# First stage of a hybrid decoder step: x in four pieces, 1 / rms applied to z, tables between groups

## The chip, the cores and the metric

One core of a Trainium2 chip. The metric is device microseconds of one execution; three runs of the kernel before are shown. TensorE (PE; its weight loads PEld), VectorE (DVE), ScalarE (ACT), GpSimd (POOL) and SyncE (SP) run side by side, tied by semaphores; POOL, SP and ACT issue the DMAs.

## The reference

One step of a two-layer decoder for 256 prompt rows and 8 x 8 sample rows, T = 320 columns in all. The first stage, `block_even_in`, computes

```
y = x * rsqrt(mean(x * x) + 1e-6) * g          # per row, g per feature, D = 2048
z = y @ w_in_even                              # 2048 x 13312
```

and, from columns of z, a gated unit, a 31-tap depthwise convolution, a layer norm, a SiLU, a pointwise 1024 x 1024 product and gates. It also expands relative-bias tables for the attention of later stages, writes k and v rows, and copies old cache rows to the outputs. Since 1 / rms is one number per row of x, x * g can be multiplied by w first and z scaled after.

## The kernel before, in words

**The projection** (`Proj`, lines 221 to 441) works on 26 groups of 512 columns of w. Each group has four quarters of 512 features, and a quarter is split into a rounded part `hi` (ACT, `make_hi`) and the rest `lo` (DVE, line 427). TensorE makes 32 matmuls with hi against xh and xl, the two parts of x (line 322, the hi pass), then 16 with lo against xh (line 328, the lo pass). A finished group leaves four PSUM banks as z (line 390 on ACT, or 439 on DVE where `scale` is given), is stored, and in groups with `rc` is also transposed back to rows (343) and copied out (398). TensorE's next group needs each bank's z read; SP loads a weight quarter (295) when its buffer is freed; hi of quarter q needs the hi pass of q - 2. The semaphore `hi_used` starts at 2 and counts hi passes.

**The list of segments** (530 to 535) names the groups: GLU is groups 0 to 3, GB 4, GB2 5, GA 6, GA2 7, Q 8 to 13, K0 to K6 14 to 20, K7 21 and 22, K8 23 and 24, K9 25. Dictionaries hang work of the convolution ahead of a segment or beside each quarter of it, on each engine (646, 719, 805). One tap is 16 DVE instructions (764 to 770), one after each lo in Q.

**The opening** is in program order on each engine. SP loads identity, x, gains, the one-hot tables and then weights, each quarter after `freed`, which TensorE raises at the start of `proj.pe` (304 to 307). TensorE transposes 16 tiles of x (654 to 659), sums squares (209), makes 19 table products in two banks (664 to 670) and only then starts the projection. DVE copies tiles (725), squares, and with the root from ACT normalises and splits x (198, 195). ACT evacuates each table by itself and stores it (617 to 623), then takes the root and the hi parts (214, 218).

**POOL's queue** issues in order: history rows and taps, the raw x, the pointwise weights, the tables expanded along diagonals (582, 583), then 100 copies of cache rows. `send(groups)` issues four copies per group, each after

```python
pool.wait_ge(proj.hi_used, 4 * g + q + 3)
```

Between them stand the convolution's own transfers: the gated unit's inputs (586, 587), the store of the result to mt (595) after the pointwise product, a wait for that store, and two gate loads (599) for which ACT's exponential (640 to 644) waits.

Of the kernel before, what the change touches and what calls it, by code (L numbers as in the profile page):

```python
# [220 lines left out]
class Proj:  # L221
# [78 lines left out]
    def pe(self, pe, quarter_wait=None, before=None, inside=None, each=None):  # L300


# [4 lines left out]
        pe.sem_inc(self.hi_used, 2)  # L307
        for i, n, src, dst, rc, g0, r0 in self.segments():
# [103 lines left out]
    def dve(self, dve, before=None, beside=None, ahead=None, each=None):  # L412
# [5 lines left out]
        for seg in self.segments():  # L418
# [25 lines left out]
def table_jobs(k):  # L444


    jobs, c = [], 0
    for g in range(NG):
        jobs.append(([(slice(g * NH, (g + 1) * NH), c, 0, FW)], NH, FW, k.tab_a[g]))
        c += FW  # L450
    jobs.append(([(slice(0, CH), c, 0, FW)], CH, FW, k.tab_c))
    c += FW
    for i in range(NQ):
        parts = []
        for g in range(NG):
            parts.append((slice(g * NH, (g + 1) * NH), c, g * P, P))
            c += P
        for g in range(NG):
            parts.append((slice(g * NH, (g + 1) * NH), c, NG * P + g * NQ, NQ))
            c += NQ  # L460
        jobs.append((parts, NH, SA, k.tab_sa[i]))
    for dst, width in ((k.tab_hc, HC), (k.tab_hw, HWC)):
        for o in range(0, width, 512):
            n = min(512, width - o)
            jobs.append(([(slice(0, CH), c + o, 0, n)], CH, n, dst[:, o:o + n]))
        c += width
    return jobs, c
# [13 lines left out]
def block_even_in(nc, k):  # L481
# [5 lines left out]
    with k.scope():  # L487
# [5 lines left out]
        xT, xl = k.sb_and_lo("xT1", [P, KT, T])  # L493
        xh = k.sb("xh1", [P, KT, T], F32R)
        gcol = k.sb("gcol1", [P, KT])
        jobs, ncols = table_jobs(k)
# [3 lines left out]
        relb = k.sb("relb", [NBUCK + 1, NG * NH])  # L500
# [3 lines left out]
        tab = y[0:CH, :, :].rearrange("p c t -> p (c t)")[:, 0:1024].rearrange("p (s n) -> p s n", s=2)  # L504
# [9 lines left out]
        x_loaded, g_loaded, tab_loaded, xt_stored = (k.sem(n) for n in ("x_loaded", "g1_loaded", "tab_loaded", "xt_stored"))  # L514
        consts_loaded, consts_set = k.sem("consts_loaded"), k.sem("consts_set")
        turned, xT_ready = k.sem("x_turned"), k.sem("xT_ready")
# [10 lines left out]
        norm = Norm(k, "1", xT, xT, gcol, nbank, hi=xh, lo=xl)  # L527

        GLU, GB, GB2, GA, GA2, Q, K0, K1, K2, K3, K4, K5, K6, K7, K8, K9 = range(16)
        proj = Proj(k, "1", k.w_in_even, xh, xl, banks,  # L530
                    [(4, Z_A, Z_A, None), (1, Z_GB, Z_GB, None), (1, Z_GB + GW, Z_GB + GW, None), (1, Z_GA, Z_GA, None),
                     (1, Z_GA + GW, Z_GA + GW, None), (6, 0, 0, None)]
                    + [(1, QKV + n * GW, QKV + n * GW, n * GW) for n in range(7)]
                    + [(n, QKV + g * GW, QKV + g * GW, g * GW) for g, n in ((7, 2), (9, 2), (11, 1))],
                    zt=k.zt, rows=k.kv, row_banks=rbanks)
        with nc.Block() as block:
            @block.sync
            def _(sp):
                sp.dma_start(k.ident[:, :], k.c_ident).then_inc(consts_loaded, 16)
                sp.dma_start(xrow[:, 0:2, :], k.x_prompt.rearrange("(t p) n -> p t n", p=P)).then_inc(x_loaded, 16)  # L540
                sp.dma_start(xrow[0:NS, 2, :], k.x_sample).then_inc(x_loaded, 16)
                sp.dma_start(gcol[:, :], k.norm_even).then_inc(g_loaded, 16)
                sp.dma_start(onehot, k.c_onehot).then_inc(tab_loaded, 16)
                sp.dma_start(relb[0:NBUCK, :], k.rel_bias).then_inc(tab_loaded, 16)
                proj.sync(sp)
# [4 lines left out]
            def _(pool):  # L550
# [3 lines left out]
                link(pool.memset(relb[NBUCK:NBUCK + 1, :], 1.0))  # L554
                pool.memset(up[:, :, 0:H], 0.0).then_inc(padded, 1)
                for i in range(2):
# [4 lines left out]
                pool.wait_ge(xT_ready, KT)  # L561
                pool.dma_start(k.xt.rearrange("(k p) t -> p k t", p=P), xT[:, :, :]).then_inc(xt_stored, 16)
                pool.wait_ge(tab_done, len(jobs))
                pool.dma_start(pw[:, :, :], k.conv_pw_w.rearrange("(c p) n -> p c n", p=P)).then_inc(pw_in, 16)
                for b in range(NB):
                    pool.dma_start(k.out_conv_s[b, 0:H - NQ, :], k.state_b_conv[b, NQ:H, :]).then_inc(s_copied, 16)
# [13 lines left out]
                for i in range(2):  # L580
                    pool.wait_ge(tab_stored[i], 16 * len(jobs[i::2]))
                pool.dma_start(k.toe_a.rearrange("g h p n -> (g h) p n"), dram_ap(k.tab_a, P - 1, [(FW, NG * NH), (-1, P), (1, NP)])).then_inc(toe_stored, 16)
                pool.dma_start(k.toe_c, dram_ap(k.tab_c, P - 1, [(FW, CH), (-1, P), (1, NP)])).then_inc(toe_stored, 16)
# [4 lines left out]
                sent += send((4, 5, 6, 7))  # L588
# [4 lines left out]
                sent += send(range(8, 20))  # L593
# [2084 lines left out]
```

## Time and profile before

| what | us |
|---|---|
| three runs | 2610.41, 2613.99, 2611.34 |
| median | 2611.34 |
| span of the profiled execution | 2613.9 |
| profiled execution's own time (the run that fits the span) | 2613.99 |
| PE busy | 2340.0 (90%) |
| PE weight loads busy | 2091.2 (80%) |
| DVE busy | 1241.1 (47%) |
| ACT busy | 771.1 (30%) |
| POOL busy | 340.8 (13%) |

Busy shares are averages over six stages; the first one ends at about 935 us, and it is the one changed. A busy PE is not PE at its peak, since matmuls are pipelined. The granted clock is given as a share of full speed.

### The profile page before, as it was taken

The page shows a single profiled execution, that of the slowest core. Times are in us where ns is not written, and L with a number is a line of the kernel's source. Part 1 is how long each engine was busy: PE and PEld are TensorE (multiplying, and loading weights), DVE is VectorE, ACT ScalarE, POOL GpSimd, SP SyncE. Part 2 cuts the span into 40 slices and gives each one's busy share as a digit, 9 for nine tenths or more (in the row PEclk, how much of TensorE's full clock was granted, in tenths as well). Part 3 has the DMA queues.
Part 4 walks back from the last instruction along what each step waited for, and adds up shares of the span by engine and source line. Part 5 has one row for each costly group of instructions (what it writes and reads, how often), then busy time and mean ns, then how long its engine had stood idle before and what let it go on. Part 6 is the DMA issues. An engine that isn't in the chain of part 4 may idle for free. (4 is left out here: it accounts for less than half of the span.)

```text
span 2613.9 us, 49665 instructions
## 1 busy us (share of the span) xinstructions
PE 2340.0 (90%) x18794; PEld 2091.2 (80%) x18794; DVE 1241.1 (47%) x2259; ACT 771.1 (30%) x1144; POOL 340.8 (13%) x560
## 2 busy tenths in 40 slices
PE   7699999988999958999599999976999999877597
PEld 3699999988889936767499999974888888666497
DVE  2435599943536514434255337720334434427443
ACT  1433333333323312222133223311333333214233
POOL 0100100000000012222035011003000000003022
PEclk8899999999999979999899999997999999859799
DMA  4999989977759879999787999976654554323496
GB/s 118 326 316 325 310 292 311 315 249 248 269 227 332 307 266 350 396 393 397 272 326 272 341 337 369 324 259 161 208 197 161 174 180 143 128 85 114 152 341 209
DMA packets 246793, 686.11 MB, mean 262 GB/s; under 512 B 33701, under 2 KB 67021, under 8 KB 243259
## 3 DMA queue, kind: packets, MB, share of 16 engines
q1 hardware_dynamic: 194380, 397.65, 44.2%
q0 software_dynamic: 25680, 250.05, 26.7%
q10 hardware_dynamic: 26624, 36.91, 4.0%
q8 instruction: 75, 1.23, 0.2%
q14 instruction: 34, 0.28, 0.0%
HBM read 631.32 MB, written 250.80 MB: 337 GB/s over the span
## 5 line engine op out<-in xcount | busy, mean ns | idle before, releaser
L427 DVE TENSOR_TENSOR w_lo<-w,w_hi 128x2048 fp32r<-128x2048 f32 x180 | 419.1, 2337 | 266.0 <-ACT w_hi L365 252.2
L365 ACT CAST w_hi<-w 128x2048 fp32r<-128x2048 f32 x176 | 335.1, 1907 | 678.0 <-PE zb L322 258.3
L322 PE MATMUL zb<-xh,w_hi 128*128 128x320 f32 x1664 | 493.4, 310 | 23.9 <-ACT w_hi L361 20.6
L322 PE MATMUL zb<-xT_lo,w_hi 128*128 128x320 f32 x1664 | 491.2, 309 | 0.0
L322 PEld LDWEIGHTS zb<-xh,w_hi 128*128 128x128 f32 x1664 | 313.8, 189 | 25.2 <-ACT w_hi L361 20.7
L322 PEld LDWEIGHTS zb<-xT_lo,w_hi 128*128 128x128 f32 x1664 | 313.9, 189 | 0.2
L328 PE MATMUL zb<-xh,w_lo 128*128 128x320 f32 x1664 | 266.1, 312 | 15.5 <-DVE w_lo L427 15.5
L328 PEld LDWEIGHTS zb<-xh,w_lo 128*128 128x128 f32 x1664 | 252.5, 191 | 16.5 <-DVE w_lo L427 16.5
L1989 PE MATMUL hb<-xtc,cmp_w 128*128 128x254 f32 x1024 | 252.0, 383 | 0.7 <-ACT xtc L1920 0.7
L322 PE MATMUL zc<-xh,w_hi 128*128 128x320 f32 x704 | 208.4, 311 | 1.5 <-DVE xT L434 1.4
L322 PE MATMUL zc<-xl,w_hi 128*128 128x320 f32 x704 | 207.7, 310 | 0.0
L1989 PEld LDWEIGHTS hb<-xtc,cmp_w 128*128 128x128 f32 x1024 | 182.3, 191 | 22.1 <-issue 3.8
L1032 PE MATMUL kps<-ident,ka 128*128 128x128 f32 x832 | 138.2, 292 | 17.0 <-DMA ka<-in_cache_a_kv 17.0
L1920 ACT COPY xtc<-xrb 128x512 f32<-128x512 f32 x128 | 74.9, 585 | 250.3 <-PE xrb L1979 250.3
L576 POOL DMA_DIRECT2D out<-in_cache_a_kv x100 | 49.9, 499 | 720.2 <-PE zb L322 720.2
L1003 DVE COPY ktt<-kps 128x512 f32<-128x512 f32 x104 | 71.9, 692 | 147.3 <-PE kps L1032 147.3
L1032 PEld LDWEIGHTS kps<-ident,ka 128*128 128x128 f32 x832 | 91.6, 145 | 57.7 <-issue 39.7
L322 PEld LDWEIGHTS zc<-xh,w_hi 128*128 128x128 f32 x704 | 132.7, 189 | 2.1 <-issue 1.9
L322 PEld LDWEIGHTS zc<-xl,w_hi 128*128 128x128 f32 x704 | 132.6, 188 | 0.1
L328 PE MATMUL zc<-xh,w_lo 128*128 128x320 f32 x704 | 112.5, 313 | 3.3 <-DVE w_lo L427 3.3
L1003 ACT COPY ktt<-kps 128x512 f32<-128x512 f32 x104 | 60.9, 586 | 178.7 <-PE kps L1032 178.7
L328 PEld LDWEIGHTS zc<-xh,w_lo 128*128 128x128 f32 x704 | 106.9, 191 | 3.6 <-DVE w_lo L427 3.6
(413 smaller groups left out, 3480.5 us busy)
## 6 DMA issues: line engine op xcount, KB each, us to landing
out<-in_cache_a_kv POOLq DMA_DIRECT2D x144, 960.0 KB, 6.8
w<-in_w_in_even SPq DMA_DIRECT2D x104, 1024.0 KB, 7.9
ka<-in_cache_a_kv SPq DMA_DIRECT2D x24, 2048.0 KB, 19.3
va<-in_cache_a_kv SPq DMA_DIRECT2D x24, 2048.0 KB, 22.8
w<-in_w_in_odd SPq DMA_DIRECT2D x44, 1024.0 KB, 8.0
sel<-in_cache_c_kv SPq DMA_DIRECT2D x128, 256.0 KB, 5.1
out<-in_cache_a_kv POOLq DMA_DIRECT2D x32, 1008.0 KB, 6.7
raw<-in_cache_c_kv SPq DMA_DIRECT2D x120, 256.0 KB, 4.0
```

What stands on the lines that cost most here:

```text
L322: ins = pe.matmul(self.banks[c][:, 0:T], self.hi[:, q % 2, j, c * P:(c + 1) * P], x[:, q * self.kq + j, :], start=(q == 0 and j == 0 and m ...
L328: ins = pe.matmul(self.banks[c][:, 0:T], self.lo[:, q, j, c * P:(c + 1) * P], self.xh[:, q * self.kq + j, :], start=False, stop=(q == self ...
L365: act.copy(self.hi[:, q % 2, :, :], self.wt[:, q % 4, :, :]).then_inc(self.hi_ready, 1)
L427: dve.tensor_tensor(self.lo[:, q, :, :], self.wt[:, q, :, :], self.hi[:, q % 2, :, :], ALU.subtract).then_inc(self.lo_ready, 1)
L576: pool.dma_start(*pieces[sent + n]).then_inc(copied, 16)
L1003: copy(ktt[:, q % 2, :], kps[q % 2][:, :]).then_inc(sem, 1)
L1032: ins = pe.transpose(kps[q % 2][:, j * P:(j + 1) * P], kt[g][:, r, h * HD:(h + 1) * HD], k.ident[:, :])
L1920: act.copy(xt[:, 2 * kv:2 * kv + 2, :, chunks:chunks + 2 * n].rearrange("p g l (u n) -> p u (g l) n", n=n), xr[:, :].rearrange("p (u c n) ...
L1989: ins = pe.matmul(hb[i][:, 0:CG * NCS], cmp.w1[:, i, l, :], xt[:, 2 * i:2 * i + 2, l % CS, l // CS:l // CS + NCS], start=(l == 0), stop=(l ...
```

## The change

x is loaded in four pieces of 512 features between the four quarters of group 0's weights, and the projection is opened (its buffers freed) before anything else. Eight tiles of x are transposed ahead of group 0, four after its first quarter, four after its second. From each transposed tile in PSUM, ACT writes xh = x * g rounded, DVE writes xl = x * g - xh, and one of them copies raw x for the store to DRAM. ACT squares the rows of x with a sum along the row, the root is put on a diagonal and spread by three small matmuls after the last quarter, and z is multiplied by it on DVE. The 19 table jobs become five rounds of up to four, each job on 32 partitions of a bank, and stand ahead of groups 4, 5 and 6. Q has three taps a group in place of four, so the convolution ends one segment later. New semaphores are left out here.

```diff
@@ Proj
+    def open(self, pe):
         for q in range(self.nq - 1):
             pe.sem_inc(self.freed[q], 1)
         pe.sem_inc(self.tile_done, 4)
         pe.sem_inc(self.hi_used, 2)
...
+                    if thrice and i == thrice[0] and q < 3:
+                        thrice[1](it * 3 + q)
@@ block_even_in
-        GLU, GB, GB2, GA, GA2, Q, K0, K1, K2, K3, K4, K5, K6, K7, K8, K9 = range(16)
+        FIRST, GLU, GB, GB2, GA, GA2, Q, K0, K1, K2, K3, K4, K5, K6, K7, K8, K9, K10 = range(18)
         proj = Proj(k, "1", k.w_in_even, xh, xl, banks,
-                    [(4, Z_A, Z_A, None), ...
+                    [(1, Z_A, Z_A, None), (3, Z_A + GW, Z_A + GW, None), ...
-                    + [(1, QKV + n * GW, QKV + n * GW, n * GW) for n in range(7)]
-                    + [(n, QKV + g * GW, QKV + g * GW, g * GW) for g, n in ((7, 2), (9, 2), (11, 1))],
-                    zt=k.zt, rows=k.kv, row_banks=rbanks)
+                    + [(1, QKV + n * GW, QKV + n * GW, n * GW) for n in range(8)]
+                    + [(n, QKV + g * GW, QKV + g * GW, g * GW) for g, n in ((8, 2), (10, 1), (11, 1))],
+                    zt=k.zt, rows=k.kv, row_banks=rbanks, scale=rx[:, :])
@@ SP
+                load_x(0)
+                proj.sync(sp, lambda q: load_x(q) if q else None)
@@ POOL
+                for c in range(4):
+                    pool.wait_ge(raw_act, 2 * c + 2)
+                    pool.wait_ge(raw_dve, 2 * c + 2)
+                    pool.dma_start(k.xt[c * 512:(c + 1) * 512, :]..., y[:, c % 2 * 4:c % 2 * 4 + 4, :]).then_inc(xt_stored[c], 16)
+                pool.dma_start(onehot, k.c_onehot).then_inc(tab_loaded, 16)
...
-                sent += send((4, 5, 6, 7))
+                sent += send((4, 5, 6))
+                pool.wait_ge(tab_done, len(rounds))
+                pool.dma_start(pw[:, :, :], ...)
...
+                sent += send((7,))
                 pool.wait_ge(c_evac, 4)
...
-                sent += send(range(8, 20))
+                sent += send(range(8, 22))
                 pool.wait_ge(o_ready, KB)
                 pool.dma_start(k.mt[NH * HD:, :]..., y[:, :, :]).then_inc(o_stored, 16)
                 pool.wait_ge(o_stored, 16)
                 for buf, z in ((u, Z_GA), (y[:, :, :], Z_GB)):
                     pool.dma_start(buf, k.zt[z:z + WB, :]...).then_inc(gate_in, 16)
-                sent += send((20, 21, 22))
+                sent += send((22, 23, 24))
@@ ACT
+                def x_chunk(c):
+                    if c >= 2:
+                        act.wait_ge(xt_stored[c - 2], 16)
+                    for t in range(4 * c, 4 * c + 4):
+                        act.wait_ge(turned, t + 1)
+                        if t % 2:
+                            act.copy(y[:, t % 8, :], tbanks[t % 4][:, 0:T]).then_inc(raw_act, 1)
+                        act.activation(xh[:, t, :], tbanks[t % 4][:, 0:T], ACT.Copy, scale=gcol[:, t:t + 1]).then_inc(x_hi, 1)
+                def squares():
+                    for c in range(4):
+                        for j, m in enumerate(sizes):
+                            act.activation(xrow[0:m, j, ...], xrow[0:m, j, ...], ACT.Square,
+                                           accum_out=sums[0:m, j, c:c + 1]).then_inc(sq_done, 1)
...
-                proj.act(act, {GB2: glu_exp, K3: deviation, K4: silu_exps, K7: lambda e: gate_exps(e, 0), K8: lambda e: gate_exps(e, 1)})
+                proj.act(act, {GB: lambda e: tables(e, (0, 1)), GB2: second_gates, GA: lambda e: tables(e, (4,)),
+                               K4: deviation, K5: silu_exps, K8: lambda e: gate_exps(e, 0), K9: lambda e: gate_exps(e, 1)}, ahead=beside_first)
@@ PE
+                turn_x(0)
+                turn_x(1)
+                proj.pe(pe, lambda e, q: e.wait_ge(x_ready, 4 * q + 4),
+                        {GB: lambda e: tables(e, (0, 1)), GB2: lambda e: tables(e, (2, 3)), GA: history_and_last,
+                         Q: new_rows, K3: sum_y, K4: sum_var, K7: pointwise}, inside=beside_first, opened=True)
@@ DVE
-                proj.dve(dve, {GB: history, GA2: spread_u, Q: first_tap, K1: last_taps, K2: centre, K3: scale, K6: pointwise},
-                         {GB2: lambda n: glu(n), GA: lambda n: glu(n + 4), Q: lambda n: tap(n + 1), K0: lambda n: tap(n + 25),
-                          K4: lambda n: silu(n), K5: lambda n: silu(n + 4), K7: lambda n: gate(0, n), K8: lambda n: gate(1, n)})
+                proj.dve(dve, {GA: history, GA2: spread_u, Q: first_tap, K3: centre, K4: scale, K7: pointwise},
+                         {FIRST: root_of_x, GB2: lambda n: glu(n), GA: lambda n: glu(n + 4), K0: lambda n: tap(n + 19),
+                          K1: lambda n: tap(n + 23), K2: lambda n: tap(n + 27), K5: lambda n: silu(n), K6: lambda n: silu(n + 4),
+                          K8: lambda n: gate(0, n), K9: lambda n: gate(1, n), K10: lambda n: gate(1, n + 4)}, ahead=x_chunk, thrice=(Q, lambda n: tap(n + 1)))
```

After the change FIRST is group 0, GLU 1 to 3, GB to Q as before, K0 to K7 are groups 14 to 21, K8 is 22 and 23, K9 24, K10 25.

## Rows read from the trace of the kernel before

**Rows 1.** Windows: us, busy PE, PEld, DVE, ACT, POOL (instructions), PEclk, DMA share, GB/s.
```profile
44.00:46.00 2.00, 1.70 (x6) 0.20 (x4) 0.00 (x0) 0.94 (x3) 0.00 (x0) 1.00 0.03 6
48.00:50.00 2.00, 2.00 (x17) 1.26 (x16) 0.00 (x0) 0.74 (x2) 0.00 (x0) 0.50 0.08 19
60.00:80.00 20.00, 6.48 (x12) 1.25 (x10) 9.50 (x18) 8.55 (x17) 7.50 (x11) 0.50 0.69 254
100.00:120.00 20.00, 20.00 (x139) 20.00 (x138) 4.58 (x2) 6.29 (x7) 0.00 (x0) 1.00 0.82 288
```

**Rows 2.** Order of time, ACT: start, us, instruction, idle before it and what ended it.
```profile
115.94 0.96 ACT L390 COPY z<-zb 128x320 f32<-128x320 f32 x2 [1.54 <-PE zb L328]
...
117.64 0.43 ACT L390 COPY z<-zb 128x320 f32<-128x320 f32 x1 [0.16 <-PE zb L328]
...
144.10 0.96 ACT L390 COPY z<-zb 128x320 f32<-128x320 f32 x2 [5.77 <-PE zb L328]
...
521.65 0.96 ACT L390 COPY z<-zb 128x320 f32<-128x320 f32 x2 [5.73 <-PE zb L328]
...
524.58 1.54 ACT L398 COPY rows<-rb 128x512 f32<-128x512 f32 x3 [0.80 <-PE rb L343]
...
554.96 0.96 ACT L390 COPY z<-zb 128x320 f32<-128x320 f32 x2 [5.73 <-PE zb L328]
...
601.63 1.28 ACT L633 ACT_TABLE_LOAD   x1 [2.07 <-issue]
...
774.96 2.34 ACT L644 ACTIVATE xrow<-xrow 128x2560 f32<-128x2560 f32 x1 [1.31 <-issue]
```

**Rows 3.** Order of time, all engines, opening.
```profile
16.25 14.71 PE L658 MATMUL zb<-ident,xrow 128*128 128x128 f32 x48 [16.25 <-DMA xrow<-in_x_sample]
...
85.77 1.89 ACT L361 CAST w_hi<-w 128x2048 fp32r<-128x2048 f32 x1
...
87.72 0.63 PE L322 MATMUL zb<-xh,w_hi 128*128 128x320 f32 x1 [20.63 <-ACT w_hi L361]
...
88.42 0.47 PE L322 MATMUL zb<-xh,w_hi 128*128 128x320 f32 x1
...
88.69 0.47 PE L322 MATMUL zb<-xT_lo,w_hi 128*128 128x320 f32 x1
...
91.19 0.31 PE L322 MATMUL zb<-xT_lo,w_hi 128*128 128x320 f32 x1
```

**Rows 4.** Waits of SyncE's queue: who waited for whom, us, times, longest.
```profile
SPq L295 <- PEq L305: 61.5, 1, 61.5
```

**Rows 5.** DMA of 0 to 20 us: GB/s in 40 slices; one load, KB, us to landing.
```profile
GB/s 0 0 0 3 128 213 131 295 410 442 377 459 360 459 311 344 328 311 270 303 262 238 229 166 235 240 123 214 149 270 314 527 158 9 118 414 118 0 119 358
...
xrow<-in_x_sample SPq DMA_DIRECT2D x1, 512.0 KB, 14.2
```

**Rows 6.** Line 439 (third stage): ns min/median/max, first and last start.
```profile
L439 DVE TENSOR_TENSOR z<-zc,rs x44: 491/492/493, 1448.0 to 1749.7; 128x320 f32<-128x320 f32 x44
```

**Rows 7.** Order of time: weight loads of two consecutive 512-column table passes.
```profile
59.17 0.15 PEld L669 LDWEIGHTS rb<-wide,relb 33*16 33x16 f32 x1 [0.71 <-issue]
...
60.03 0.13 PEld L669 LDWEIGHTS rb<-wide,relb 33*16 33x16 f32 x1 [0.72 <-ACT y L621]
```

**Rows 8.** Order of time, POOL: store of mt, second gate load.
```profile
741.33 0.94 POOL L595 DMA_DIRECT2D mt<-y  x1 [40.26 <-DVE y L798]
...
748.06 0.88 POOL L599 DMA_DIRECT2D y<-zt  x1
```

**Rows 9.** DMA issues of 735 to 775 us: KB, us to landing.
```profile
y<-zt POOLq DMA_DIRECT2D x1, 1280.0 KB, 11.7
```

**Rows 10.** DMA issues of 60 to 110 us.
```profile
toe_c<-tab_c POOLq DMA_DIRECT2D x1, 2048.0 KB, 40.1
```

**Rows 11.** Order of time, DVE: two consecutive lo's with a tap between.
```profile
493.23 2.38 DVE L427 TENSOR_TENSOR w_lo<-w,w_hi 128x2048 fp32r<-128x2048 f32 x1
...
500.17 2.38 DVE L427 TENSOR_TENSOR w_lo<-w,w_hi 128x2048 fp32r<-128x2048 f32 x1
```

More of the change, by code:

```diff
@@ L307, in pe @@
         pe.sem_inc(self.hi_used, 2)
+    def pe(self, pe, quarter_wait=None, before=None, inside=None, each=None, opened=False):
+        if not opened:
+            self.open(pe)
         for i, n, src, dst, rc, g0, r0 in self.segments():
@@ L410, in act, with dve @@
                 group(n - 1, seg, False, (lambda q: each(n - 1, q)) if each else lambda q: None)
-    def dve(self, dve, before=None, beside=None, ahead=None, each=None):
+    def dve(self, dve, before=None, beside=None, ahead=None, each=None, thrice=None):
         if self.residual is not None:
@@ L644, in gate_exps, with beside_first, second_gates @@
                     act.activation(e, (u, y[:, :, :])[i], ACT.Exp, scale=-1.0).then_inc(gate_exp, 1)
-                proj.act(act, {GB2: glu_exp, K3: deviation, K4: silu_exps, K7: lambda e: gate_exps(e, 0), K8: lambda e: gate_exps(e, 1)})
+                def beside_first(q):
+                    if q < 3:
+                        x_chunk(q + 1)
+                    else:
+                        squares()
+                def second_gates(act):
+                    tables(act, (2, 3))
+                    glu_exp(act)
@@ L647, in _ @@
+                proj.act(act, {GB: lambda e: tables(e, (0, 1)), GB2: second_gates, GA: lambda e: tables(e, (4,)),
+                               K4: deviation, K5: silu_exps, K8: lambda e: gate_exps(e, 0), K9: lambda e: gate_exps(e, 1)}, ahead=beside_first)
                 for i in range(2):
-                    act.wait_ge(tab_stored[i], 16 * len(jobs[i::2]))
+                    act.wait_ge(tab_stored[i], 16 * sum(len(r) for r in rounds[i::2]))
             @block.tensor
             def _(pe):
+                proj.open(pe)
@@ L662, in _, with turn_x @@
-                pe.wait_ge(tab_loaded, 32)
-                def tables(pe):
-                    for n, (parts, m, width, dst) in enumerate(jobs):
+                def turn_x(c):
+                    pe.wait_ge(xc_loaded[c], 32)
+                    for t in range(4 * c, 4 * c + 4):
+                        if t >= 4:
+                            pe.wait_ge(x_ready, t - 3)
+                            pe.wait_ge(raw_act, (t - 3) // 2)
+                            pe.wait_ge(raw_dve, (t - 2) // 2)
+                        for j, m in enumerate(sizes):
+                            ins = pe.transpose(tbanks[t % 4][:, j * P:j * P + m], xrow[0:m, j, t * P:(t + 1) * P], k.ident[0:m, 0:m])
+                        ins.then_inc(turned, 1)
@@ new lines, in spread_root, with beside_first @@
+                def spread_root(pe):
+                    pe.wait_ge(diag_ready, 3)
+                    pe.wait_ge(x_ready, KT)
+                    pe.wait_ge(raw_act, KT // 2)
+                    pe.wait_ge(raw_dve, KT // 2)
+                    for j, m in enumerate(sizes):
+                        ins = pe.matmul(nbank[:, j * P:j * P + m], k.ones[0:m, :], diag[0:m, j, 0:m], start=True, stop=True)
+                    ins.then_inc(rx_done, 1)
+                def beside_first(q):
+                    if q < 2:
+                        turn_x(q + 2)
+                    if q == 3:
+                        spread_root(pe)
@@ L666, in tables @@
+                def tables(pe, some):
+                    pe.wait_ge(consts_set, 4)
+                    pe.wait_ge(tab_loaded, 16 * (NG + 2))
+                    for n in some:
                         if n >= 2:
                             pe.wait_ge(tab_evac, n - 1)
-                        for heads, c, o, w in parts:
-                            ins = pe.matmul(rbanks[n % 2][0:m, o:o + w], relb[:, heads], onehot[:, c:c + w], start=True, stop=True)
+                        for j, (parts, m, width, dst) in enumerate(rounds[n]):
+                            for rows, c, o, w in parts:
+                                ins = pe.matmul(rbanks[n % 2][32 * j:32 * (j + 1), o:o + w], relb[:, rows, :], onehot[:, c:c + w], start=True, stop=True)
@@ L673, in history @@
                     pe.wait_ge(h_in, 32)
-                    pe.wait_ge(tab_evac, len(jobs))
+                    pe.wait_ge(tab_evac, len(rounds))
                     for c in range(KB):
@@ L757, in first_tap @@
                     for i in range(2):
-                        dve.wait_ge(tab_stored[i], 16 * len(jobs[i::2]))
+                        dve.wait_ge(tab_stored[i], 16 * sum(len(r) for r in rounds[i::2]))
                     for j in range(2):
```

176 lines of the change are left out of this document (105 added, 71 removed).

## The prediction

> **What bounds the kernel now.** I read the stretches of time first, then the waits, then the order of time inside the opening, and last the ends of the 26 weight groups. Apart from breaks that the convolution puts in, TensorE is the bound of the first stage once it runs: 100 to 120 us is full [rows 1], and one group takes 144.10 - 115.94 = 28.16 us from its first evacuated tile to the next [rows 2], 192 matmuls at 0.147 us. The opening is the exception. From 60 to 80 us TensorE does 6.48 us of work [rows 1], and its first projection matmul starts at 87.72 after 20.63 us of waiting for a split weight quarter [rows 3]. Nothing was being fetched meanwhile: SyncE's queue held the first weight quarter 61.5 us for the semaphore that TensorE raises only when it gets to the projection [rows 4]. So the opening is a chain (x landed, transposed, squared, tables, root, normalised, split), one engine at a time. The last tile of group 0 is evacuated from 117.64 on [rows 2], so group 1 has TensorE from about 117.5.
>
> The profiled span is 2613.9 us, which fits the run of 2613.99; the median shown is 2611.34, 2.6 lower. I make the sum against the span and take 2.6 off. Some 5 us, 0.2%, is what a measurement of this kernel can tell from no change.
>
> **A. The opening: -63.5 us.** Removed: the table load ahead of the weights, the normalising pass, the 32 passes of the sum of squares on TensorE, and all table work before group 0. Weights are freed at once, so SyncE issues x piece 0, quarter 0, x piece 1, quarter 1 and so on. The first ten half-microseconds of the opening moved 0.81 MB, later ones some 330 GB/s [rows 5]; identity, gains and x piece 0 are 0.73 MB, so piece 0 is there at about 6 us. Piece 1 comes after 2.43 MB, at about 9.9 us. 16 tiles took 14.71 us to transpose, 0.92 each [rows 3], so eight tiles end at 13.6 and group 0 begins near 14. ACT (0.43 us a copy from PSUM [rows 2], two operations at odd tiles) and DVE (0.49 [rows 6], two at even ones) take about that long per tile and follow one tile behind. Group 0 holds 28.16 us of matmuls and the other eight tiles, 7.4 us: 49.5. Each restart at the low clock costs 1.5 us, as at 87.72: matmuls start 0.27 apart instead of 0.147 for 3.3 us [rows 3]; between one and three of those give 51 to 54. The squares on ACT (12 at about 0.51, the price of a 128x512 copy, one third of 1.54, plus a table load of 1.28 [rows 2]) start when the last quarter is split, about 41, and with root and diagonal end near 51, beside quarter 3. Then the spread of the root, its copy and the first multiplied tile add 2.3 us. Group 1 starts between 53 and 56.5; if the transposes run faster between matmuls it is 50. I take 54: 117.5 - 54 = 63.5. Bounds -67 to -59.
>
> The writing of raw x to DRAM gates x pieces 2 and 3 on ACT and DVE. It is one 0.66 MB store each, issued 10 us ahead of need; I charge nothing. If it landed after 20 us, group 0 would slip by up to 5.
>
> **B. Tables between groups: +18.5 us.** The 19 jobs become five rounds with the same matmul columns, 1536 + 1632 + 1632 + 2048 + 542 = 7390, now on TensorE's path ahead of groups 4, 5 and 6. A 512-column pass takes 0.86 us at the low clock [rows 7] and each matmul makes two, so 7390 columns take 12.4 us at the full clock. Ahead of group 6 TensorE also waits for three small evacuations before the history transposes: 1.2 us. The clock is the open part. In the trace it was granted 1.00 at 44 us and 0.50 at 48, while tables kept TensorE 100% busy [rows 1]. If the 5.3 and 6.2 us stretches lose it as that one did, about 4 us in, they and the groups behind pay 1.3 + 2.2 + 2 x 1.5 = 6.5; if not, nothing. I take 5. The 19 evacuations become 7, and the 19 stores stay (4 + 4 + 4 + 4 + 3). They delay ACT's next split, which is due only a quarter (7.04 us) later; ahead of group 5 the exponentials stand behind them too, and that fits with nothing to spare. Bounds +8 to +20.
>
> **C. A wait that the change adds: +14 us.** On POOL's queue the cache pieces are paced by group. The store of the convolution's result (mt) now stands behind `send(range(8, 22))`, before it stood behind `range(8, 20)`. Pointwise moved one segment, from group 20 to group 21; the piece count moved by two. The last of these waits is for hi_used 4 x 21 + 3 + 3 = 90, that is for the last hi pass of group 21, though the result is ready before that group begins. So mt goes out 2.35 us before group 21 ends. From mt's issue to the last landing of the gate loads took 748.06 + 11.7 - 741.33 = 18.4 us [rows 8, 9], and one cache piece is now directly ahead, up to 3 us more. Before, that lay beside group 20. Now ACT asks for it at the start of group 22: landed 16 to 19 us after group 21's end, then 2.34 us of exponential [rows 2] and 1.89 of split [rows 3], so 20.3 to 23.2. Queued behind this wait on ACT are splits 1 to 3 of group 22; DVE's lo waits for them and TensorE for both. TensorE needs split 1 at 9.1 us (row transposes 2.1, quarter 7.04). It stalls 11.2 to 14.1, and 1.5 more for the clock. I take 14. Bounds 0 (hidden after all) to +30, if each link lands as the slow scratch stores do (40.1 us [rows 10]).
>
> **D. z leaves PSUM on DVE: 0.** One multiplication is 0.49 us [rows 6] against ACT's 0.43 copy; 13 row groups wait for the last tile, +0.8. In the tap groups DVE is full: 500.17 - 493.23 = 6.94 us a quarter [rows 11] against TensorE's 7.04. The change takes a tap out of every group there, 4.7 us, more than four multiplications add. Group K0 keeps four taps and now also evacuates: it ends about 1.9 us late. Against that, K1 took 554.96 - 521.65 = 33.3 us [rows 2] because two taps stood ahead of its first lo; these go, -3.1 against 30.2 for 28.16 plus row transposes. ACT's 104 copies off its list are worth nothing, since ACT waits for TensorE in these groups. Bounds -3 to +5.
>
> **E. Late scratch traffic: 0.** 9 MB of pointwise weights and expanded tables leave POOL behind group 6 instead of at 67 us. What hides them: a weight quarter may take 28.16 - 7.04 - 2.35 = 18.8 us to land before its split is late, and group 8 has slack of its own for the conv rows. If the cover fails, one or two late quarters, +15.
>
> **The sum:** -63.5 + 18.5 + 14 + 0 + 0 = -31, so 2582.9 on the profile's own account and 2580 for the median.
>
> **Rivals.**
> - *C costs nothing* (0.15): the gate loads land during group 21 after all, 2580 - 14 = 2566. For it: were the count of segments read wrong by one. Against: the arithmetic above gives 22 sets of hi passes exactly.
> - *Tables run together* (0.15): four matmuls of rounds 0 and 3 lie in four separate 32-partition column strips. If TensorE works them at once, those rounds take 0.64 and 0.86 instead of 2.6 and 3.4 us, and with the clock staying up B falls by 9.5, to about 9: 2570.5. For: separate strips, and no evacuation between. Against: in the trace every table matmul stood alone in the same strip, so nothing there shows overlap. The Trainium skill, "TensorE: Matmul & The Clock Gate", Part 3, says that matmuls in different column strips run concurrently, 2.38 times faster with three; no run here shows it. By that rule alone, with the clock as I have it, the sum would be 4.5 lower.
> - *Scratch traffic crowds the weights* (0.10): E at +15 gives 2595. For: the same transfers, from 67 us on, brought the DMA share of 60 to 80 us to 0.69 with almost nothing else moving [rows 1], and toe_c took 40.1 us to land [rows 10]. Against: group 0's split at 85.77 did not wait for weights.
> - *x pieces come late* (0.05), so that the opening hardly overlaps: if pieces share the engines so that each lands as x_sample did, 14.2 us after its issue [rows 5], group 0 starts 9 us later: 2589.
> - *Slower* (0.04): the chain mt, gate loads at group 22 as the one place. Its price passes the gain when it takes more than 18.4 + 31 = 49 us; two links at 40.1 us, as the slow scratch stores [rows 10], would be 80 and give 2580 + 62 = 2642. Against: all three transfers of that chain fitted into 18.4 us with a similar load around.
>
> **How the numbers follow.** The forecast has 0.51, the rivals 0.49 as given. The range 2565 to 2597 holds the forecast with its bounds, each of the first four rivals alone, and leaves out the first two together and the slower one. Slower by over 0.2% is 0.04; within 0.2% 0.03, if crowding and C are both at their worst; faster 0.93.
>
> **What would show it.** Right: first projection matmul near 14 us, group 1's near 54; SyncE's 61.5 us wait gone; TensorE idle 11 to 14 us inside group 22 with ACT waiting for the gate loads; 5 to 7 us of tables ahead of groups 4 and 5 with the granted clock falling; K0 to K2 evenly near 30 us. Wrong: no gap in group 22; a gap in groups 7 to 9 with ACT waiting for weights; group 1 after 60.

## The result, and the profile after

| | before | after |
|---|---|---|
| median of 6 runs, us | 2614.7 (2610.41 to 2620.48) | 2601.22 (2596.5 to 2608.03) |
| ratio, 95% interval | | 0.9942 [0.9927, 0.9956] |
| span of the profiled execution, us | 2613.9 | 2594.9 (own time 2596.50) |

The changed kernel is 13.5 us faster; 31 were forecast. In the profiles the first stage, for which the sum was made, ends 13.0 us earlier (first instruction of the next stage: 936.44 us before, 923.48 after), close to the difference of the medians, so the error is looked for in this stage. The two spans differ by more, 19.0 us: the profiled execution after is the fastest of its six, 4.7 us under their median, and the other 6.0 us lie in later stages, which the change leaves as they were. One correction to the account ahead of the prediction: after, the span stands 1.6 us below the execution's own time, so the span of 2613.9 belongs rather to a run near 2615.5 (there is one of 2615.41) than to the one of 2613.99.

The first table reads the stage by its groups: from the first evacuated tile of z in one group to that in the next (ScalarE before [rows 2], VectorE after), and the gap from the last group's first tile to the next stage. Each column is one execution, and a stretch can differ by some us between executions of the same code: group 4 of the kernel before took 33.62 us here and 31.47 in experiment 4, which leaves that group as it was.

| stretch | before, us | after, us | difference |
|---|---|---|---|
| first tile of group 0 | 115.94 | 54.73 | -61.2 |
| groups 4, 5, 6 (tables, history) | 33.62 + 27.28 + 28.16 | 35.31 + 34.76 + 35.17 | +16.2 |
| groups 8, 9 | 35.05 + 28.16 | 36.20 + 39.03 | +12.0 |
| group 22 | 30.28 | 50.30 | +20.0 |
| all other groups | | | -4.1 |
| last group's z to the next stage | 15.85 | 19.96 | +4.1 |
| sum | | | -13.0 |

**The opening.** TensorE after, in order of time; these answer to [rows 3].

```profile
9.02 2.78 PE L735 MATMUL rb<-ident,xrow 128*128 128x128 f32 x9 [9.02 <-DMA xrow<-in_x_sample]
...
14.17 2.81 PE L735 MATMUL rb<-ident,xrow 128*128 128x128 f32 x9 [1.46 <-DMA xrow<-in_x_sample]
...
17.83 0.63 PE L327 MATMUL zb<-xh,w_hi 128*128 128x320 f32 x1
...
23.06 0.40 PE L327 MATMUL zb<-xl,w_hi 128*128 128x320 f32 x1
...
27.40 1.73 PE L735 MATMUL rb<-ident,xrow 128*128 128x128 f32 x9
```

The projection starts at 17.83 instead of 87.72, and the third piece is transposed between its quarters. The first matmul of group 1 comes at 55.37. SyncE's 61.5 us wait [rows 4] is gone: its waits of 0 to 120 us are now those of a full weight buffer.

```profile
SPq L295 <- PE zb L333: 97.6, 13, 13.7
```

**The tables.** Windows after (us; busy PE, PEld, DVE, ACT, POOL with instructions; granted clock, DMA share, GB/s), beside the first stretch of tables, which ran from 140.01 to 144.82.

```profile
140.00:142.00 2.00, 2.00 (x27) 1.56 (x27) 1.91 (x3) 0.48 (x1) 0.00 (x0) 1.00 0.17 71
142.00:143.00 1.00, 1.00 (x17) 0.95 (x15) 0.81 (x1) 0.00 (x0) 0.00 (x0) 0.86 0.66 125
143.00:145.00 2.00, 2.00 (x20) 1.77 (x19) 0.00 (x0) 0.00 (x0) 0.00 (x0) 0.50 0.76 199
145.00:149.00 4.00, 4.00 (x16) 4.00 (x17) 0.00 (x0) 2.03 (x2) 0.00 (x0) 0.50 0.91 337
149.00:152.00 3.00, 3.00 (x21) 3.00 (x20) 2.29 (x1) 0.43 (x2) 1.78 (x2) 0.91 0.13 18
```

As in [rows 1], the clock goes from 2.4 to 1.2 GHz while TensorE is busy all the time with tables, and group 4's matmuls run on at 1.2 to about 149. In experiments 1 to 3 the clock stayed at 1.00 there and the same group took 32.24 us, so the low clock cost 3.1 of its 35.31.

**Groups 8 and 9.** Where transfers of 243 to 330 us landed, after (issues, KB each, median us to landing):

```profile
w<-in_w_in_even SPq DMA_DIRECT2D x10, 1024.0 KB, 21.6
out<-in_cache_a_kv POOLq DMA_DIRECT2D x10, 960.0 KB, 23.9
wide<-in_conv_pw_w POOLq DMA_DIRECT2D x1, 4096.0 KB, 22.6
toe_a<-tab_a POOLq DMA_DIRECT2D x1, 3072.0 KB, 35.7
toe_c<-tab_c POOLq DMA_DIRECT2D x1, 2048.0 KB, 47.0
```

The weight quarters of the kernel before, in 270 to 350 us (from the same point of group 6 on, 289 to 376 us, the median is 7.6):

```profile
w<-in_w_in_even SPq DMA_DIRECT2D x11, 1024.0 KB, 7.7
```

And the waits of 305 to 345 us after (who waited for whom; us in total, times, longest):

```profile
ACT w_hi L370 <- DMA w<-in_w_in_even: 24.0, 3, 16.3
...
PE zb L327 <- ACT w_hi L370: 8.0, 1, 8.0
```

The prediction gave a weight quarter 18.8 us of cover. In this stretch the median was 21.6, so ScalarE's split waited for weights, and TensorE for the split. This is the gap in groups 7 to 9 that the prediction named as a sign of being wrong.

**Group 22.** POOL's queue after, in order of time, then ScalarE and TensorE (answers to [rows 8]):

```profile
761.78 0.49 POOL L601 DMA_DIRECT2D out<-in_cache_a_kv  x1 [6.55 <-PE zb L327]
762.44 0.96 POOL L625 DMA_DIRECT2D mt<-y  x1 [0.17 <-issue]
772.76 0.90 POOL L629 DMA_DIRECT2D xrow<-zt  x1 [9.37 <-DMA mt<-y]
773.66 0.88 POOL L629 DMA_DIRECT2D y<-zt  x1
...
787.08 2.34 ACT L705 ACTIVATE xrow<-xrow 128x2560 f32<-128x2560 f32 x1 [20.36 <-DMA y<-zt]
...
791.35 0.61 PE L327 MATMUL zb<-xh,w_hi 128*128 128x320 f32 x1 [18.36 <-ACT w_hi L370]
```

The store of mt leaves only behind the last cache piece of group 21, and from its issue to ScalarE's exponential 24.6 us pass (762.44 to 787.08); 18.4, and up to 3 more, were forecast. TensorE stands still for 18.36 us; 11.2 to 14.1 were forecast. While the store was under way the DMA engines were twice as busy as in [rows 8]; windows after, then before:

```profile
762.00:768.00 6.00, 5.42 (x41) 5.15 (x40) 4.17 (x5) 1.55 (x3) 1.23 (x2) 1.00 0.87 275
```

```profile
741.00:748.00 7.00, 7.00 (x48) 7.00 (x49) 4.37 (x3) 1.91 (x1) 1.77 (x2) 1.00 0.45 187
```

**The end of the stage**, after, POOL:

```profile
903.12 0.49 POOL L601 DMA_DIRECT2D out<-in_cache_a_kv  x1 [6.55 <-PE zb L327]
903.59 0.95 POOL L635 DMA_DIRECT2D gate<-y  x1
...
923.48 0.20 POOL L1054 MEMSET zero_sa<- 128x128 f32 x1 [18.94 <-POOLq L2695]
```

Behind its last wait for a DMA, POOL's queue has an instruction named DRAIN. It took 9.3 to 9.5 us in the first stage of all twelve kernels profiled here, and in both of these the next stage starts 1.2 us behind its end (ns min/median/max, first and last start in us; after, then before):

```profile
L555 POOLq DRAIN  x1: 9303/9303/9303, 913.0 to 913.0; - x1
```

```profile
L536 POOLq DRAIN  x1: 9548/9548/9548, 925.7 to 925.7; - x1
```

Before, the second gate was stored at 890.77, one group ahead of the end, and the last thing POOL waited for was the last cache piece: the DRAIN starts 5.1 us behind the last group's first tile. Now the gate's 1280 KB go out at 903.59, behind the last cache piece, and take 9.1 us to land; POOL waits for them, and its DRAIN starts 9.5 us behind that tile. This makes up the 4.1 us: the DRAIN starts 4.4 us later and is 0.2 us shorter. The gap repeats: 15.8 us in both kernels with the old order, 19.8 to 20.9 in all seven that store the gate whole at the very end.

### The profile page after: what moved, and what is told of

The parts are those of the page before. It is cut to its first block and busy times, and to the rows that moved or that the text cites. A ratio compares the mean times of both kernels' runs of the same rounds, so it can differ in the third digit from the quotient of the medians.

```text
span 2594.9 us, 49299 instructions
## 1 busy us (share of the span) xinstructions
PE 2319.6 (89%) x18768; PEld 2085.7 (80%) x18768; DVE 1272.5 (49%) x2328; ACT 731.3 (28%) x1060; POOL 345.7 (13%) x570
## 5 line engine op out<-in xcount | busy, mean ns | idle before, releaser
L327 PE MATMUL zb<-xh,w_hi 128*128 128x320 f32 x1664 | 499.8, 313 | 31.9 <-ACT w_hi L370 30.1
L327 PE MATMUL zb<-xl,w_hi 128*128 128x320 f32 x1664 | 496.6, 311 | 0.0
L327 PEld LDWEIGHTS zb<-xh,w_hi 128*128 128x128 f32 x1664 | 318.5, 191 | 34.8 <-issue 24.9
L327 PEld LDWEIGHTS zb<-xl,w_hi 128*128 128x128 f32 x1664 | 318.0, 191 | 0.2
L1150 PEld LDWEIGHTS kps<-ident,ka 128*128 128x128 f32 x832 | 91.5, 145 | 57.2 <-issue 40.1
L446 DVE TENSOR_TENSOR z<-zb,rx 128x320 f32<-128x320 f32 x104 | 50.6, 492 | 139.4 <-PE zb L333 133.5
```

The costliest lines, as they stand in the source:

```text
L327: ins = pe.matmul(self.banks[c][:, 0:T], self.hi[:, q % 2, j, c * P:(c + 1) * P], x[:, q * self.kq + j, :], start=(q == 0 and j == 0 and m ...
L446: dve.tensor_tensor(self.z[:, c, :], self.banks[c][:, 0:T], self.scale, ALU.mult).then_inc(self.z_ready, 1)
L1150: ins = pe.transpose(kps[q % 2][:, j * P:(j + 1) * P], kt[g][:, r, h * HD:(h + 1) * HD], k.ident[:, :])
```

## The experiments

Ratios are to the kernel before, run beside each kernel on the same chip; 0.1% is 2.6 us. The changed kernel stands at 0.9942. What two of the expectations call column loads are transfers that are paced with the weight groups: in the first, the cache pieces that a send issues; in the second, the weight quarters. In the first, only the pieces of group 21 stand ahead of the wait, which is for the convolution's result; the pw stores of the second are the load of the pointwise weights.

**1. The store of mt early again.** One group's four cache pieces leave the queue ahead of the wait for the convolution's result, so that the store is again due in the pointwise segment.

```
-                sent += send(range(8, 22))
+                sent += send(range(8, 21))
...
-                sent += send((22, 23, 24))
+                sent += send((21, 22, 23))
...
-                        sent += send((25,))
+                        sent += send((24, 25))
```

> Theory (late wait): the only edit takes the last column loads of the pointwise window (21 and 22) out from ahead of the wait for the gate's rows, so that the mt store starts right behind group 20's rows as before. TensorE's 18.4 us stall in group 22 goes, group 22 takes about 30 us instead of 50.3, and the time falls by 18 to 20 us, to about 2582. Rival (column loads are slow for another reason, such as the traffic on the queues, and the stall only moves): 0 to 5 us less, 2596 to 2601.

Measured: 2587.06 us, 0.9879 [0.9864, 0.9894]. The stall is gone; POOL's rows of this kernel:

```profile
739.91 0.96 POOL L625 DMA_DIRECT2D mt<-y  x1 [40.29 <-DVE y L915]
745.66 0.90 POOL L629 DMA_DIRECT2D xrow<-zt  x1 [4.79 <-DMA mt<-y]
```

and TensorE's only wait of note there:

```profile
778.13 0.39 PE L327 MATMUL zb<-xh,w_hi 128*128 128x320 f32 x1 [1.01 <-ACT w_hi L370]
```

Group 22 took 31.44 us, 18.9 less. By the ratios the time fell by 0.63%, 16.5 us, a little under the forecast: group 9 was longer here (43.7 against 39.0), and group 19 too (36.0 against 32.1).

**2. The expanded tables late.** The two transfers toe_a and toe_c move from behind group 6 into the pointwise window; the store of mt stays late.

```
-                pool.dma_start(k.toe_a...)
-                pool.dma_start(k.toe_c...)
...
-                sent += send(range(8, 22))
+                sent += send(range(8, 21))
+                pool.dma_start(k.toe_a...)
+                pool.dma_start(k.toe_c...)
+                sent += send((21,))
```

> Only the two big scratch transfers toe_a and toe_c move, from behind group 6 to the pointwise window; the pw stores stay. Theory (those 5 MB are what delays the column loads of groups 8 and 9): group 9 takes 28.2 us again instead of 39.0, group 8 35.1 instead of 36.2, about 11 us less, near 2590. Rival (the pw stores or the column pieces alone do it): group 9 stays above 36 us and the time falls by 3 us at most.

Measured: 2591.28 us, 0.9895 [0.988, 0.991], 12.3 us less by the ratios. Transfers of 243 to 330 us, and the first tiles of groups 8 and 9:

```profile
w<-in_w_in_even SPq DMA_DIRECT2D x11, 1024.0 KB, 7.9
```

```profile
303.17 2.25 DVE L446 TENSOR_TENSOR z<-zb,rx 128x320 f32<-128x320 f32 x4 [2.66 <-PE zb L333]
331.33 2.25 DVE L446 TENSOR_TENSOR z<-zb,rx 128x320 f32<-128x320 f32 x4 [2.77 <-PE zb L333]
```

Weight quarters land in 7.9 us again and group 9 takes 28.16. The 4 MB of pointwise weights, which stayed in place, do not make the delay by themselves; the 5 MB of toe_a and toe_c beside them do.

**3. Both.**

> Both edits. If the late wait and the scratch traffic are two separate costs they add: 18 to 20 and 11, about 30 us less, near 2570. Rival (moving toe_a and toe_c into the pointwise window puts them beside the gate's chain of mt store and load and lengthens that by several us): 2575 to 2585.

Measured: 2569.48 us, 0.9807 [0.9793, 0.982]: 35 us below the changed kernel by the ratios. Group 9 takes 28.16, group 22 30.74. These are two separate costs. The sum is more than the 16.5 and 12.3 of the two alone, since group 9, which was longer in experiment 1, falls here as well. The pointwise window bears the 5 MB: mt's store is still waited for only 4.78 us there.

**4. The late wait in the kernel before.** Nothing of the change but the order of two sends.

```
-                sent += send(range(8, 20))
+                sent += send(range(8, 21))
...
-                sent += send((20, 21, 22))
+                sent += send((21, 22))
```

> The kernel before with the late wait alone: the order of sends in the pointwise window is that of the changed kernel, nothing else. Theory: a stall of TensorE near 18 us appears in group 22 and the time rises by 15 to 20 us, to about 2630. Rival (the stall needs the changed kernel's other traffic): within 4 us of the kernel before.

Measured: 2639.33 us, 1.0063 [1.0039, 1.0087], 16.5 us more; in the profiles the stage ends 21.8 us later (958.27 against 936.44), with one of the two longest of this kernel's four executions. Pointwise stands beside group 20 here, so the stall comes in group 21: 51.95 us for 29.48.

```profile
769.66 0.94 POOL L595 DMA_DIRECT2D mt<-y  x1 [0.16 <-issue]
781.76 0.90 POOL L599 DMA_DIRECT2D xrow<-zt  x1 [11.16 <-DMA mt<-y]
...
799.16 0.60 PE L322 MATMUL zb<-xh,w_hi 128*128 128x320 f32 x1 [19.02 <-ACT w_hi L365]
```

The late wait makes the stall with none of the change's other traffic. It also shows where the chain gets longer than [rows 8] say: issued at the end of a weight group, the store of mt is waited for 9.4 to 11.2 us, in the pointwise window 4.8 to 4.9.

**5. The order of the table matmuls**, on top of experiment 3. Neighbours go to the four column strips of the bank instead of six in a row to one.

```
-                        for j, (parts, m, width, dst) in enumerate(rounds[n]):
-                            for rows, c, o, w in parts:
+                        for i in range(max(len(r[0]) for r in rounds[n])):
+                            for j, (parts, m, width, dst) in enumerate(rounds[n]):
+                                if i < len(parts):
+                                    rows, c, o, w = parts[i]
```

> On top of the kernel with both transfers moved. The matmuls of the bias tables are the same, but their order within a round is changed: neighbours now go to the four different column strips of the PSUM bank instead of six in a row to one strip. Theory (matmuls on different strips run beside each other, as the four of the first round did in about 0.67 us): rounds 1 and 2 take about 0.8 us instead of about 3, the two stretches of TensorE fall from 3.9 and 4.1 us to about 2 each, and the time by about 4 us. Rival (neighbours on one strip already overlap, or the order does not matter): the stretches keep 3.9 and 4.1 us and the time stays within 1.5 us.

Measured: 2568.23 us, 0.9807 [0.9792, 0.9823]: no gain in time. The two stretches of tables in experiment 3:

```profile
138.66 3.89 PE L762 MATMUL rb<-wide,relb 33*32 33x384 f32 x56
...
170.83 4.38 PE L762 MATMUL rb<-wide,relb 33*32 33x128 f32 x56
```

and with the new order, with what TensorE then waited for in 165 to 205 us:

```profile
138.76 1.67 PE L764 MATMUL rb<-wide,relb 33*32 33x384 f32 x56
...
168.90 1.95 PE L764 MATMUL rb<-wide,relb 33*32 33x128 f32 x56
```

```profile
PE zb L327 <- ACT w_hi L370: 5.2, 1, 5.2
```

The mechanism of the theory holds: the same 56 matmuls take 1.67 us instead of 3.89 in the first stretch, with the granted clock at 1.00 in both kernels, and 1.95 instead of 4.38 in the second. Group 4 gained its 2.0 (30.21 against 32.24). Group 5 lost 2.4 (37.84 against 35.48), because there ScalarE is the bound: behind the tables' evacuations and store issues stood a table load and the exponential of the gated linear unit, and behind those the casts that TensorE needs. The granted clock fell too while TensorE stood idle:

```profile
180.00:184.00 4.00, 0.70 (x3) 0.73 (x4) 2.46 (x2) 4.00 (x3) 0.00 (x0) 0.66 0.67 257
184.00:188.00 4.00, 4.00 (x17) 4.00 (x17) 3.81 (x5) 0.96 (x1) 0.00 (x0) 0.50 0.18 70
```

In experiments 3 and 9, where the wait is 1.3 and 0.5 us, it was 1.00 throughout 180 to 188 us.

**6. The end of the stage**, on top of experiment 3: eight cache pieces go out unpaced in the pointwise window, so that groups 24 and 25 have none, and each gate is stored in halves.

```
                 sent += send(range(8, 21))
+                for piece in pieces[sent:sent + 8]:
+                    pool.dma_start(*piece).then_inc(copied, 16)
+                sent += 8
...
-                    if i:
-                        sent += send((24, 25))
-                    pool.wait_ge(gate_ready, KB * (i + 1))
+                    for half in range(2):
+                        pool.wait_ge(gate_ready, KB * i + 4 * half + 4)
```

> On top of the kernel with both transfers moved. Eight of the cache copies that were paced with groups 22 to 25 go out in the pointwise window, and the second gate is stored in two halves, the first as soon as it is ready, so that less traffic stands beside the last stores of the stage. Theory (the last stores land late because of that traffic): the time from the last evacuation of z (its first of four) to the first instruction of the next stage falls from 20.8 us to about 14 to 16, and the total by 4 to 6 us. Rival (the last store's own latency sets it): within 1.5 us, and the extra copies may lengthen the gate's chain.

Measured: 2566.2 us, 0.9804 [0.9788, 0.982]. The gap at the end fell from 20.8 to 9.3 us (875.87 to 885.20), more than expected. The trace gives another reason than the theory's traffic: the last half of the gate is all that POOL still waits for, its DRAIN starts at 873.3, ahead of the last group's first tile, and is over at 882.8, before the last rows are stored. Which of the two edits does how much was not separated. But group 22 went from 30.7 to 35.9: the eight pieces lay ahead of the gate's chain.

```profile
POOL xrow L632 <- DMA mt<-y: 21.6, 1, 21.6
```

In the profile the stage ends 6.9 us earlier; in the time the two can't be told apart.

**7. x loaded at once**, on top of experiment 3: all of x ahead of the weights, and the first transpose waits for all four pieces.

```
-                load_x(0)
-                proj.sync(sp, lambda q: load_x(q) if q else None)
+                for c in range(4):
+                    load_x(c)
+                proj.sync(sp, lambda q: None)
...
-                    pe.wait_ge(xc_loaded[c], 32)
+                    for i in range(4):
+                        pe.wait_ge(xc_loaded[i], 32)
```

> On top of the kernel with both transfers moved. x is loaded ahead of the projection's weights and TensorE's first transpose waits for all four pieces, so this takes back the part of the change that starts on a quarter of x. Theory (the pieces are worth their earlier start): the first transposes move from 7.9 us to about 14, the first evacuation of z from 53.4 us to 57 to 59, and the time rises by 4 to 6 us. Rival (the opening's length is set by the steps behind x, and the pieces bring nothing): the first evacuation of z within 1 us of 53.4.

Measured: 2576.95 us, 0.9842 [0.9829, 0.9856], 9 us slower than experiment 3 by the ratios.

```profile
16.25 2.79 PE L737 MATMUL rb<-ident,xrow 128*128 128x128 f32 x9 [16.25 <-DMA xrow<-in_x_sample]
```

The first transposes move from 7.30 to 16.25 us, and the first tile of z from 53.38 to 60.37, 7.0 more where 4 to 6 were expected. Group 19, outside the opening, was 2.6 us longer too (34.62 for 31.99). So of the opening's 61 us the four pieces, with their places between the weights, bring about 7; the rest is what was taken out from between (tables, normalising pass, sum of squares ahead of the projection, SyncE's wait), which was not taken apart further.

**8. Strips and tail together.**

> The strips' order and the lighter tail together. If both are separate costs the gains add, 8 to 10 us below the kernel with both transfers moved, near 2560. Rival: only one of them holds, 4 to 5 us.

Measured: 2565.98 us, 0.9805 [0.9784, 0.9826]. Neither gain reached the time, for the reasons of 5 and 6: group 5 38.13, group 22 37.40, gap 9.3.

**9. The exponential early**, on top of experiment 5. ScalarE takes it at the end of group 4, where it waits for z.

```
-                    tables(act, (2, 3))
-                    glu_exp(act)
...
+            if tail and seg[0] in tail:
+                tail[seg[0]](act)
...
+                           tail={GB: glu_exp})
```

> On top of the strips' order: ScalarE takes the exponential of the gated linear unit at the end of group 4, in the 7.9 us in which it waits for z, and no longer behind the tables of rounds 2 and 3 in group 5. Theory (the strips' gain was lost to TensorE's wait for ScalarE's casts, 5.2 us in group 5, behind 3.6 us of that exponential and its table load): the wait falls to about 1.6 us or less, group 5 takes 31 to 34 us instead of 37.8, and the total falls by 4 to 7 us against the strips' order alone. Rival (the casts are late because of the clock or the weights' landing): group 5 stays over 36 us.

Measured: 2563.1 us, 0.9803 [0.979, 0.9817]. ScalarE's rows:

```profile
161.78 2.34 ACT L692 ACTIVATE xrow<-xrow 128x2560 f32<-128x2560 f32 x1
...
176.80 3.71 ACT L370 CAST w_hi<-w 128x2048 fp32r<-128x2048 f32 x2 [1.93 <-PE zb L327]
```

Group 5 takes 30.94 us instead of 37.84 and TensorE's wait there is 0.5, as the theory said; group 4 takes 1.3 us more (31.52 for 30.21). The time hardly moved: the lower end of the expected 4 to 7 us lies inside the interval, and group 19 took 34.8 us in this profile against 31.8 in experiment 5. So the local effect is shown, its worth in the total is not.

**10. A light tail in the right place**, on top of experiment 9: gates in halves as in 6, the eight pieces behind groups 16 and 17, where TensorE waits for VectorE's sums.

```
+                for g in range(8, 21):
+                    sent += send((g,))
+                    if g in (16, 17):
+                        for piece in pieces[sent:sent + 4]:
+                            pool.dma_start(*piece).then_inc(copied, 16)
+                        sent += 4
```

> On top of the early exponential: the second gate stored in two halves, and the eight copies of groups 24 and 25 sent behind groups 16 and 17, where TensorE waits for VectorE and the queues are light, instead of in the pointwise window. Theory: the gap from the last z to the next stage stays near 9.3 us (20.8 without), and group 22 takes 31 us again (37.4 with the copies in the pointwise window): 8 to 12 us less than the early exponential alone, near 2550. Rival (the copies are late wherever they go, or the later stage gives the gain back): 4 us less at most.

Measured: 2553.7 us (2549.7 to 2560.25), 0.9768 [0.9753, 0.9783]: the fastest, 9 us below experiment 9 and about 45 below the changed kernel by the ratios. POOL at the end, its DRAIN, and group 22:

```profile
856.93 0.75 POOL L642 DMA_DIRECT2D gate<-y  x1 [25.58 <-DVE y L490]
...
872.56 0.20 POOL L1059 MEMSET zero_sa<- 128x128 f32 x1 [14.88 <-POOLq L2700]
```

```profile
L557 POOLq DRAIN  x1: 9462/9462/9462, 860.6 to 860.6; - x1
```

```profile
741.32 2.18 DVE L448 TENSOR_TENSOR z<-zb,rx 128x320 f32<-128x320 f32 x4 [10.46 <-PE zb L333]
771.68 2.25 DVE L448 TENSOR_TENSOR z<-zb,rx 128x320 f32<-128x320 f32 x4 [2.05 <-PE zb L333]
```

The gap is 9.3 us (863.23 to 872.56) and group 22 takes 30.4: both hold. Of the 9 us in time some may be group 19, which took 31.78 here and 34.82 in experiment 9's profile.

## Why the prediction was wrong

The sign and the mechanisms of A, B and C were right. What failed is the step "Late scratch traffic: 0", with 12.0 us of the miss; the size of C, with 6.0; and the end of the stage, for which the sum had no term, with 4.1. The sum missed by about 18 us, and the range ended 4 us below the median. Term by term:

| term | forecast (bounds) | measured | miss |
|---|---|---|---|
| A, opening | -63.5 (-67 to -59) | -61.2 | +2.3 |
| B, tables between groups | +18.5 (8 to 20) | +16.2 | -2.3 |
| C, late store of mt | +14 (0 to 30) | +20.0 | +6.0 |
| D, z on VectorE | 0 (-3 to +5) | -4.1 | -4.1 |
| E, late scratch traffic | 0 (rival: +15) | +12.0 | +12.0 |
| end of the stage | not in the sum | +4.1 | +4.1 |

**A was right.** Group 1's first matmul came at 55.37, where 54 (53 to 56.5) was forecast. The x pieces landed 3 to 4 us later than forecast (9.02 and 14.17 for 6 and 9.9), and the projection started at 17.83 for 14. Only one stretch at 1.2 GHz followed in the projection, to 23.06, and the later transposes ran faster between matmuls (1.73 + 0.64 us for four tiles, against 2.78 + 0.98 in the first piece), which gave back 1.4 us for each of two pieces. The squares on ScalarE were to run from 41 to 51 with the root; they started at 41.66 and the root was there at 50.75. One reading behind A was too strong: while SyncE's queue held the weights, POOL's scratch transfers did move data (254 GB/s in 60 to 80 us [rows 1]).

**B was right in size, partly for other reasons.** That the misses in it cancelled is luck. The stretches of tables took 4.81 and 4.12 us where 5.3 and 6.2 at the full clock were counted; the clock fell in one of them and not in both; and TensorE waited 2.1 us in group 5 for ScalarE's casts, which had been thought to fit "with nothing to spare". Neighbours on different strips do run beside each other; the rival "tables run together" named this, and experiment 5 shows it. The Trainium skill, "TensorE: Matmul & The Clock Gate", Part 3, which the prediction cited, says that such matmuls run concurrently. The traces agree: with the strips alternated, 56 matmuls took 1.95 us instead of 4.38. The rival's price, B near 9, does not come with this alone, since a shorter stretch uncovers the next late thing: in experiment 5 TensorE waits 5.2 us for ScalarE's casts, and groups 4 to 6 together are still 14.5 us longer than before. With the exponential early (experiment 9) they are 8.7 us longer.

**C failed on size.** The place and the cause were as forecast, and experiments 1 and 4 show it from both sides. The step "From mt's issue to the last landing of the gate loads took 748.06 + 11.7 - 741.33 = 18.4 us" carried over a duration from a quiet stretch: in the pointwise window the store is waited for 4.9 us at a DMA share of 0.45, at the end of group 21 9.4 us at a share of 0.87, beside weight loads and a cache piece. The chain took 24.6, more than the 3 us allowed on top. The bounds were not of one piece either: each link at 40.1 us is priced at +30 in C and, with two such links, at +62 on top of the forecast among the rivals.

**E failed outright, and is most of the miss.** The step "a weight quarter may take 28.16 - 7.04 - 2.35 = 18.8 us to land before its split is late" set a cover, but the landing time under load was never put beside it. The rows were there: toe_c needed 40.1 us [rows 10] and the DMA share was 0.69 with almost nothing else moving [rows 1]. Behind group 6 the same transfers meet weights and cache pieces, and the quarters took 21.6. The rival "scratch traffic crowds the weights" had +15, much nearer than the forecast's zero. Experiment 2 shows that toe_a and toe_c are the cause.

**D** was not separated by a run, and its row holds all groups that no other term names. The two effects with a size came as forecast: K0's group took 29.91 for 28.16 us (+1.8; 1.9 forecast), K1's 29.79 for 33.31 (-3.5; -3.1 forecast). The other two large parts are not D's. Group 1's 0.85 us belong to the opening, whose first tile waits for the copy of the root. The pointwise group's 2.1 (66.8 for 68.92) are no gain of the change, since the kernel of experiment 4, where ScalarE still evacuates z, takes 66.71 there as well.

**The end of the stage was left out of the sum.** The prediction looked at where the gates are loaded, not at where the second one is stored. The change moves it by one group, to the very end, and with it POOL's last wait and the 9.3 us DRAIN behind that. Experiments 6 and 10 show that this place holds more than the 4.1 us: without the pieces and half of the gate the DRAIN is over before the last rows are stored, and the gap is 9.3, well below the 15.85 of before.

**What stays open:** why the clock falls in the first stretch of tables in one execution and at the end of the second in another (experiment 3 kept 1.00 in 140 to 144 us and had 0.82 and 0.75 in 172 to 180); why group 19 takes 31.8 to 36.0 us; how much of the opening's rest belongs to which removed step; and what POOL's DRAIN does in its 9.3 us.

## What to carry to other kernels

When a change moves transfers, count what each queue holds at the new place, and set a cover against the landing time that the trace shows under such load, not against the quiet one. A DMA issue behind a paced list inherits the pace of the last item ahead of it: one group's four pieces too many were worth 16 to 20 us. And follow a moved step to the end of its stage: whatever it pushes back may come out as the last store, and what a queue does behind its last wait (here the DRAIN of 9.3 us) is hidden only when that wait ends early.

## What the runs showed of the hardware

The 1280 KB store of [rows 8] took 5.3 us to land in the pointwise window, 9.9 at the end of a weight group in the changed kernel and 11.5 in experiment 4, and was waited for 21.6 us behind eight cache pieces and the expanded tables. Weight quarters of 1 MB landed in 7.9 us (median) beside the cache pieces and the pointwise weights, and in 21.6 with the 5 MB of expanded tables as well. POOL's DRAIN at the end of the stage took 9.3 to 9.5 us in twelve kernels. The granted clock fell from 1.00 to 0.50 (1.2 GHz) in 142 to 145 us of the changed kernel, in which TensorE was busy all the time, but the same code kept 1.00 in 140 to 144 us of experiment 3. Small matmuls (33 rows, 32 columns of weights) on alternating strips ran more than twice as fast in a stretch as in rows of six on one strip (1.67 us against 3.89, both at a granted clock of 1.00).
